# Rows of the relative biases built on eight partitions in the first stage, and the band mask written by memsets, in a streaming encoder step

## The chip, the cores and the metric

One core of a Trainium2 chip runs the whole program. The metric is the device time of one execution in microseconds (us), here the median of three runs of the kernel before. TensorE is the matrix engine, VectorE, ScalarE and GpSimd compute on rows, SyncE issues most DMAs. In the profile they are PE (PEld for its weight loads), DVE, ACT, POOL and SP; a "q" behind the name marks an instruction of the engine's queue, such as a DMA issue.

## What is computed

One layer of a hybrid encoder for 1024 prompt frames (8 tiles of 128 rows) and 8 x 16 sample frames (a ninth tile): projections, chunk-band softmax attention with a learned bias by clipped distance, retention, a merge, a two-level mixture of experts and an embedding gate. What the change touches is the bias of the attention:

```python
def rel_bias_block(table, n_q, n_k, offset):
    dist = jnp.arange(n_q)[:, None] + offset - jnp.arange(n_k)[None, :]
    idx = jnp.clip(dist, -REL_CLIP, REL_CLIP) + REL_CLIP
    return table[:, idx].astype(F32)

# per chunk of 64 queries, over its own and the 8 chunks before
bias = rel_bias_block(table, CHUNK, band, WINDOW_A)
s = jnp.einsum('bqhd,bkhd->bhqk', q, k).astype(F32) * (HEAD_DIM_A ** -0.5) + bias[None]
p = jax.nn.softmax(s, axis=-1)
```

The table has 8 heads (HA) and 257 distances (2 * CLIP + 1).

## The kernel before

The work goes through stages that are separated by barriers of all engines: ab (attention projections, called a, and then retention, called b, which overlap), b2 (the retention of the sample tile), c (band attention, with products of the remaining projections "hosted" between its own), and then the merge, the experts and the embedding. Each engine's list of instructions is written out by hand; waits on semaphores order them between engines.

**Stage a** loops over nine tiles of 128 rows. SyncE first issues x of tile 0, six pieces of w_in (1024 KB each, L446), x of tile 1, three gains (L450), two panels of w_in for stage b (2048 KB each, in rows of 2048 B, L399), and then tile by tile x of tile t+2 (L439) and the stores of the results. ScalarE squares and scales x (L499, L501; `normalize`), splits the six weight pieces into a high half (L513) and evicts q and k (L520, L523). VectorE makes the low halves (L562), clears two buffers (L591, L592) and takes the sum of squares further (L541); GpSimd raises it to the power -1/2 (L428). TensorE transposes the normalized x of tile t+1 (L605) between the second and the third projection of tile t, and multiplies (L160 to L162, three products for a split pair).

**Stage b2** works on the one sample tile. SyncE loads the stage's tables, then the keys and values of stage c and the first hosted weights (L873), and stores the states (L978). ScalarE builds the biases: it loads the reversed table onto all 128 partitions (L985), loads the band mask (L986), copies the first column 511 times and then the table (L989, L990) into `skewed`, rows of 768 for each head, stores these from 128 partitions to scratch in DRAM (L992), and splits the first hosted weights (L878). It loads the scratch back with a row pitch of 767 (L996), so that partition p finds its row shifted by p: this is the bias of 128 queries against 640 keys for 8 heads, `c.bias`, 128x5120. GpSimd adds the mask to it (L1011): -1e30 for the first 64 queries against the last 64 keys, and for the last 64 queries against the first 64 keys. VectorE updates the states of the 8 samples (L1035) and then makes the low halves of the first hosted weights, two pieces of 128x2048 (L883). TensorE makes the products of the retention (L1059 to L1071).

**Stage c** begins with SyncE's load of q of tile 0 (L1138) and of rows for the hosted products; TensorE multiplies q by the keys (L1376); VectorE scales and adds `c.bias` (L1221) after a wait on `bias_ready`.

A DMA from ScalarE's queue is on DMA queue q10, one from SyncE's on q1; both use the same 16 DMA engines.

Of the kernel before, what the change touches and what calls it, by code (L numbers as in the profile page):

```python
# [8 lines left out]
ALU = mybir.AluOpType  # L9
# [3 lines left out]
P = 128  # L13
# [8 lines left out]
BAND = 512  # L22
# [144 lines left out]
def shape_constants():  # L167
# [16 lines left out]
    c["kdec_s"] = own[:, :, None] * ks[:, None, :]  # L184
    q, k = i[:, None], np.arange(NKB * P)[None, :]
    c["band"] = np.where((q < 64) & (k >= 576) | (q >= 64) & (k < 64), NEG, 0.0)
    c["halfneg"] = np.full((P, 16), -0.5)
# [151 lines left out]
def stage_ab(c):  # L339
# [20 lines left out]
    ssq, ms, rstd = work.take(2), work.take(2), work.take(2)  # L360
    vs = c.at(KV + 8 * 1024, 2, WA)
    c.rounded("a_x", hx)

# [56 lines left out]
    with nc.Block() as block:  # L420
# [14 lines left out]
        def _(sp):  # L435
            def load(t, b):
                if not (isinstance(t, int) and t == 0):
                    sp.wait_ge(*xn_ready(t - 2))
                sp.dma_start(x[:, b, :], row(c.i["x_all"], t)).then_inc(*x_in.inc(b))  # L439
# [14 lines left out]
            for n in range(1, 6):  # L454
                load_weights(n)
            load(1, 1)
            load_gain(c.g_ffn, "norm_ffn_g", c.consts_in)
            load_gain(c.g_ple, "norm_ple_g", c.consts_in)
# [35 lines left out]
        def _(act):  # L494
# [20 lines left out]
            def tile(t, b, ahead):  # L515
# [8 lines left out]
                if ahead or t == NT - 2:  # L524
                    hi(t + 1, 1 - b)
                if isinstance(t, int) and t == NT - 3:
                    panel_hi(act, 0)
                if isinstance(t, int) and t == NT - 1:
# [4 lines left out]
            hi(0, 0)  # L533
            weights_hi(range(1, 6))
            in_pairs(act, NT, tile, peel=3)

# [384 lines left out]
def stage_b2(c):  # L921
# [30 lines left out]

    table, skewed = c.at(WORK + 2 * QKB, HA, 2 * CLIP + 1), c.at(R2 + 6 * 1024, HA, SKEW)
    c.bias, band = c.at(WORK + 2 * QKB, HA, NKB * P), c.at(WORK + 2 * QKB + HA * NKB * P, NKB * P)
    table_in, skewed_done, skew_stored, bias_in = (nc.alloc_semaphore(f"b2_{n}") for n in ("table_in", "skewed_done", "skew_stored", "bias_in"))
    c.bias_ready = nc.alloc_semaphore("bias_ready")
# [4 lines left out]
    with nc.Block() as block:  # L961
# [21 lines left out]
        @block.scalar  # L983
        def _(act):
            act.dma_start(table, c.i["rel_reversed"].unsqueeze(0).to_broadcast([P, HA, 2 * CLIP + 1])).then_inc(table_in, 16)  # L985
            act.dma_start(band, c.const("band")).then_inc(bias_in, 16)  # L986
            act.wait_ge(table_in, 16)
            far = BAND - 1
            nc.scalar.activation(skewed[:, :, 0:far], table[:, :, 0:1].to_broadcast([P, HA, far]), ACT.Copy).then_inc(skewed_done, 1)  # L989
            nc.scalar.activation(skewed[:, :, far:SKEW], table, ACT.Copy).then_inc(skewed_done, 1)  # L990
            act.wait_ge(skewed_done, 2)
            act.dma_start(c.skew.rearrange("h (p n) -> p h n", p=P), skewed).then_inc(skew_stored, 16)  # L992
            for k in range(0, KD, 4):
                H.split_hi(act, 0, k, k + 4)
            act.wait_ge(skew_stored, 16)
            act.dma_start(c.bias, bass.AP(tensor=c.skew.tensor, offset=P - 1, ap=[[SKEW - 1, P], [P * SKEW, HA], [1, NKB * P]])).then_inc(  # L996
                bias_in, 16)
            act.wait_ge(bias_in, 32)

        @block.gpsimd  # L1000
        def _(pool):
# [6 lines left out]
            nc.gpsimd.tensor_tensor(rstd, ms, c.half[:, 0:HB], ALU.pow).then_inc(*rstd_ready.inc)  # L1008
            pool.wait_ge(bias_in, 32)

            nc.gpsimd.tensor_tensor(c.bias, c.bias, band.unsqueeze(1).to_broadcast([P, HA, NKB * P]), ALU.add).then_inc(c.bias_ready, 1)  # L1011

# [66 lines left out]
def stage_c(c):  # L1079
# [50 lines left out]
    with nc.Block() as block:  # L1130
# [83 lines left out]
        def _(dve):  # L1214
            dve.wait_ge(c.bias_ready, 1)

# [1589 lines left out]
```

## Time and profile before

| | us |
|---|---|
| median of 3 runs (2199.24 to 2209.74) | 2201.95 |
| the profiled execution, its own time | 2205.8 |
| span of that execution | 2204.0 |
| TensorE (PE) busy | 1979.6 (90%) |
| VectorE (DVE) busy | 1136.3 (52%) |
| ScalarE (ACT) busy | 871.5 (40%) |
| GpSimd (POOL) busy | 242.1 (11%) |

The span runs from the first to the last instruction of one execution. Busy shares are means over stages with different limits. In a timeline each row has its start and busy time, and in brackets how long the engine had been idle before it and what ended the wait. Stage a begins at 0, stage b2 lies between about 440 and 511, stage c begins at about 514.

### The profile page before, as it was taken

The page shows a single profiled execution, that of the slowest core. Times are in us where ns is not written, and L with a number is a line of the kernel's source. Part 1 is how long each engine was busy: PE and PEld are TensorE (multiplying, and loading weights), DVE is VectorE, ACT ScalarE, POOL GpSimd, SP SyncE. Part 2 cuts the span into 40 slices and gives each one's busy share as a digit, 9 for nine tenths or more (in the row PEclk, how much of TensorE's full clock was granted, in tenths as well). Part 3 has the DMA queues.
Part 4 walks back from the last instruction along what each step waited for, and adds up shares of the span by engine and source line. Part 5 has one row for each costly group of instructions (what it writes and reads, how often), then busy time and mean ns, then how long its engine had stood idle before and what let it go on. Part 6 is the DMA issues. An engine that isn't in the chain of part 4 may idle for free. (4 is left out here: it accounts for less than half of the span.)

```text
span 2204.0 us, 26565 instructions
## 1 busy us (share of the span) xinstructions
PE 1979.6 (90%) x9564; PEld 1614.8 (73%) x9564; DVE 1136.3 (52%) x1347; ACT 871.5 (40%) x1014; POOL 242.1 (11%) x232
## 2 busy tenths in 40 slices
PE   6999999965999999997998992799999999993887
PEld 5888888854877888865887881677777777772776
DVE  4234333333223233215444334799999999984443
ACT  4232000011333333324222110677777777763443
POOL 0000111122000000001221000100000000002232
PEclk9999999977999999998999995899999999996999
DMA  8445111297787554583333326699999999984231
GB/s 297 157 148 213 62 62 56 79 338 252 243 294 258 205 196 148 167 312 124 129 128 124 114 106 247 225 389 393 393 392 395 394 393 393 392 312 162 81 121 70
DMA packets 190915, 494.03 MB, mean 224 GB/s; under 512 B 16513, under 2 KB 32385, under 8 KB 180353
## 3 DMA queue, kind: packets, MB, share of 16 engines
q1 hardware_dynamic: 180128, 457.69, 56.9%
q0 software_dynamic: 7200, 26.22, 3.2%
q10 hardware_dynamic: 3520, 9.25, 1.1%
q8 instruction: 41, 0.67, 0.1%
q14 instruction: 26, 0.21, 0.0%
HBM read 402.94 MB, written 90.18 MB: 224 GB/s over the span
## 5 line engine op out<-in xcount | busy, mean ns | idle before, releaser
L2324 DVE TENSOR_TENSOR expert_w_rounded<-arena,expert_w_rounded 128x2048 fp32r<-128x2048 f32 x192 | 431.0, 2286 | 47.3 <-ACT expert_w_rounded L2281 47.3
L2281 ACT ACTIVATE expert_w_rounded<-arena 128x2048 fp32r<-128x2048 f32 x192 | 360.1, 1912 | 60.2 <-PE psum L162 38.7
L160 PE MATMUL psum<-expert_w_rounded,expert_x_rounded 128*128 128x512 f32 x768 | 311.0, 405 | 35.6 <-DVE expert_x_rounded L2337 28.4
L162 PE MATMUL psum<-expert_w_rounded,expert_x_rounded 128*128 128x512 f32 x768 | 302.3, 394 | 0.0
L161 PE MATMUL psum<-expert_w_rounded,expert_x_rounded 128*128 128x512 f32 x768 | 302.3, 394 | 0.0
L160 PEld LDWEIGHTS psum<-expert_w_rounded,expert_x_rounded 128*128 128x128 f32 x768 | 146.0, 190 | 76.6 <-issue 38.1
L160 PE MATMUL psum<-host_w_rounded,host_x_rounded 128*128 128x512 f32 x432 | 188.9, 437 | 6.9 <-DMA host_x_rounded<-hx_scratch 3.9
L162 PE MATMUL psum<-host_w_rounded,host_x_rounded 128*128 128x512 f32 x432 | 171.3, 397 | 0.0
L161 PE MATMUL psum<-host_w_rounded,host_x_rounded 128*128 128x512 f32 x432 | 170.2, 394 | 0.0
L162 PEld LDWEIGHTS psum<-expert_w_rounded,expert_x_rounded 128*128 128x128 f32 x768 | 145.9, 190 | 31.4
L161 PEld LDWEIGHTS psum<-expert_w_rounded,expert_x_rounded 128*128 128x128 f32 x768 | 146.2, 190 | 27.7
L1221 DVE SCALAR_TENSOR_TENSOR arena<-psum,arena 128x640 f32<-128x640 f32 (+4 forms) x64 | 42.1, 658 | 201.6 <-PE psum L1376 201.6
L1301 ACT ACTIVATE arena<-arena 128x640 f32<-128x640 f32 (+4 forms) x64 | 44.6, 697 | 246.3 <-DVE arena L1224 246.2
L160 PE MATMUL psum<-b_w_rounded,b_x_rounded 128*128 128x512 f32 x288 | 115.4, 401 | 0.2 <-DVE b_w_rounded L418 0.2
L162 PE MATMUL psum<-b_w_rounded,b_x_rounded 128*128 128x512 f32 x288 | 112.3, 390 | 0.0
L161 PE MATMUL psum<-b_w_rounded,b_x_rounded 128*128 128x512 f32 x288 | 112.2, 389 | 0.0
L160 PEld LDWEIGHTS psum<-host_w_rounded,host_x_rounded 128*128 128x128 f32 x432 | 82.2, 190 | 25.7 <-DMA host_x_rounded<-hx_scratch 5.7
L689 ACT ACTIVATE arena<-psum 128x512 f32<-128x512 f32 x18 | 10.8, 598 | 226.7 <-PE psum L162 226.7
L162 PEld LDWEIGHTS psum<-host_w_rounded,host_x_rounded 128*128 128x128 f32 x432 | 81.8, 189 | 18.9
L161 PEld LDWEIGHTS psum<-host_w_rounded,host_x_rounded 128*128 128x128 f32 x432 | 82.5, 191 | 16.0 <-issue 1.9
L160 PE MATMUL psum<-a_w_rounded,a_x_rounded 128*128 128x512 f32 x216 | 87.8, 406 | 5.7 <-DVE a_w_rounded L562 5.7
L160 PE MATMUL psum<-ple_w_rounded,ple_x_rounded 128*128 128x512 f32 x180 | 75.8, 421 | 15.8 <-DVE ple_x_rounded L2634 15.8
(296 smaller groups left out, 3623.3 us busy)
## 6 DMA issues: line engine op xcount, KB each, us to landing
arena<-w_gate_e SPq DMA_DIRECT2D x32, 2048.0 KB
arena<-w_up_e SPq DMA_DIRECT2D x32, 2048.0 KB, 10.6
arena<-w_down_e SPq DMA_DIRECT2D x32, 2048.0 KB, 9.4
host_x_rounded<-hx_scratch SPq DMA_DIRECT2D x54, 1024.0 KB, 5.3
y_scratch<-arena SPq DMA_DIRECT2D x49, 512.0 KB, 9.8
arena<-w_in SPq DMA_DIRECT2D x10, 2048.0 KB, 10.5
z_scratch<-arena SPq DMA_DIRECT2D x54, 256.0 KB, 4.8
arena<-x_all SPq DMA_DIRECT2D x18, 512.0 KB, 4.6
```

The source lines that it names most:

```text
L160: nc.tensor.matmul(out, x_hi, w_hi, start=first, stop=False)
L161: nc.tensor.matmul(out, x_hi, w_lo, start=False, stop=False)
L162: return nc.tensor.matmul(out, x_lo, w_hi, start=False, stop=last)
L689: nc.scalar.activation(v[:, b, h * BANK:(h + 1) * BANK], ps[:, 2 + h, :], ACT.Copy).then_inc(*bv_out.inc)
L1221: nc.vector.scalar_tensor_tensor(S[:, h % 2, 0:n], s_cols[:, 0:n], SCALE, c.bias[:, h, NKB * P - n:], ALU.mult, ALU.add).then_inc(*s_out.inc)
L1301: nc.scalar.activation(Pr[:, h % 2, 0:n], S[:, h % 2, 0:n], ACT.Exp, bias=nmax[:, h:h + 1], accum_out=rsum[:, t % 2, h:h + 1]).then_inc(*p ...
L2281: nc.scalar.activation(c.exact(his[n][:, half, :]), halves[b][n][:, half, :], ACT.Copy).then_inc(*w_hi_ready[n].inc)
L2324: nc.vector.tensor_tensor(c.exact(raw), raw, c.high(his[n][:, half, :]), ALU.subtract).then_inc(*w_lo_ready[n].inc)
```

## The change

The table is now loaded by SyncE in stage a, onto eight partitions, one for each head. ScalarE makes the two copies there, on eight partitions, behind the weight pieces and ahead of tile 1, and issues the store of `skewed` with each row repeated 128 times by a stride of zero. It waits for that store before it splits panel 0 in tile 6, since `skewed` lies where that panel's high half goes. In b2 ScalarE begins with the load of the biases. The constant mask, its load and the addition are gone; GpSimd writes -1e30 into the two corners. VectorE waits for both memsets ahead of stage c.

```diff
--- before.py
+++ after.py
@@ -182,8 +182,6 @@
     ks = np.exp(log_g[None, :] * (DEC_S - 1.0 - i[:, None] % DEC_S))
     own = (i[:, None] // DEC_S == np.arange(DEC_B)[None, :])
     c["kdec_s"] = own[:, :, None] * ks[:, None, :]
-    q, k = i[:, None], np.arange(NKB * P)[None, :]
-    c["band"] = np.where((q < 64) & (k >= 576) | (q >= 64) & (k < 64), NEG, 0.0)
     c["halfneg"] = np.full((P, 16), -0.5)
     c["before"] = (i[:, None] < i[None, :])
     c["ones"] = np.ones((P, P))
@@ -359,6 +357,8 @@
     q, k, kT = work.take(WA), work.take(2, WA), work.take(2, FA, P)
     ssq, ms, rstd = work.take(2), work.take(2), work.take(2)
     vs = c.at(KV + 8 * 1024, 2, WA)
+    table, skewed = c.at(KV, 2 * CLIP + 1, parts=HA), c.at(KV + 512, SKEW, parts=HA)
+    table_in, skewed_done, skew_stored = (nc.alloc_semaphore(f"a_{n}") for n in ("table_in", "skewed_done", "skew_stored"))
     c.rounded("a_x", hx)
 
     r = Stage(nc, "b")
@@ -454,6 +454,7 @@
             for n in range(1, 6):
                 load_weights(n)
             load(1, 1)
+            sp.dma_start(table, c.i["rel_reversed"]).then_inc(table_in, 16)
             load_gain(c.g_ffn, "norm_ffn_g", c.consts_in)
             load_gain(c.g_ple, "norm_ple_g", c.consts_in)
             load_gain(c.g_ret, "ret_norm_g", c.consts_in)
@@ -524,6 +525,7 @@
                 if ahead or t == NT - 2:
                     hi(t + 1, 1 - b)
                 if isinstance(t, int) and t == NT - 3:
+                    act.wait_ge(skew_stored, 16)
                     panel_hi(act, 0)
                 if isinstance(t, int) and t == NT - 1:
                     act.wait_ge(*xT_done(t))
@@ -532,6 +534,12 @@
             weights_hi([0])
             hi(0, 0)
             weights_hi(range(1, 6))
+            far = BAND - 1
+            act.wait_ge(table_in, 16)
+            nc.scalar.activation(skewed[:, 0:far], table[:, 0:1].to_broadcast([HA, far]), ACT.Copy).then_inc(skewed_done, 1)
+            nc.scalar.activation(skewed[:, far:SKEW], table, ACT.Copy).then_inc(skewed_done, 1)
+            act.wait_ge(skewed_done, 2)
+            act.dma_start(c.skew.rearrange("h (p n) -> h p n", p=P), skewed.unsqueeze(1).to_broadcast([HA, P, SKEW])).then_inc(skew_stored, 16)
             in_pairs(act, NT, tile, peel=3)
 
         @block.vector
@@ -950,9 +958,8 @@
 
 
 
-    table, skewed = c.at(WORK + 2 * QKB, HA, 2 * CLIP + 1), c.at(R2 + 6 * 1024, HA, SKEW)
-    c.bias, band = c.at(WORK + 2 * QKB, HA, NKB * P), c.at(WORK + 2 * QKB + HA * NKB * P, NKB * P)
-    table_in, skewed_done, skew_stored, bias_in = (nc.alloc_semaphore(f"b2_{n}") for n in ("table_in", "skewed_done", "skew_stored", "bias_in"))
+    c.bias = c.at(WORK + 2 * QKB, HA, NKB * P)
+    bias_in = nc.alloc_semaphore("b2_bias_in")
     c.bias_ready = nc.alloc_semaphore("bias_ready")
 
     def state_banks(n):
@@ -982,20 +989,10 @@
 
         @block.scalar
         def _(act):
-            act.dma_start(table, c.i["rel_reversed"].unsqueeze(0).to_broadcast([P, HA, 2 * CLIP + 1])).then_inc(table_in, 16)
-            act.dma_start(band, c.const("band")).then_inc(bias_in, 16)
-            act.wait_ge(table_in, 16)
-            far = BAND - 1
-            nc.scalar.activation(skewed[:, :, 0:far], table[:, :, 0:1].to_broadcast([P, HA, far]), ACT.Copy).then_inc(skewed_done, 1)
-            nc.scalar.activation(skewed[:, :, far:SKEW], table, ACT.Copy).then_inc(skewed_done, 1)
-            act.wait_ge(skewed_done, 2)
-            act.dma_start(c.skew.rearrange("h (p n) -> p h n", p=P), skewed).then_inc(skew_stored, 16)
+            act.dma_start(c.bias, bass.AP(tensor=c.skew.tensor, offset=P - 1, ap=[[SKEW - 1, P], [P * SKEW, HA], [1, NKB * P]])).then_inc(
+                bias_in, 16)
             for k in range(0, KD, 4):
                 H.split_hi(act, 0, k, k + 4)
-            act.wait_ge(skew_stored, 16)
-            act.dma_start(c.bias, bass.AP(tensor=c.skew.tensor, offset=P - 1, ap=[[SKEW - 1, P], [P * SKEW, HA], [1, NKB * P]])).then_inc(
-                bias_in, 16)
-            act.wait_ge(bias_in, 32)
 
         @block.gpsimd
         def _(pool):
@@ -1006,9 +1003,11 @@
                                         kdec[:, n, :].unsqueeze(2).to_broadcast([P, HB, DK]), ALU.mult).then_inc(*km_ready.inc)
             pool.wait_ge(*ms_ready(0))
             nc.gpsimd.tensor_tensor(rstd, ms, c.half[:, 0:HB], ALU.pow).then_inc(*rstd_ready.inc)
-            pool.wait_ge(bias_in, 32)
-
-            nc.gpsimd.tensor_tensor(c.bias, c.bias, band.unsqueeze(1).to_broadcast([P, HA, NKB * P]), ALU.add).then_inc(c.bias_ready, 1)
+            pool.wait_ge(bias_in, 16)
+            pool.wait_ge(*rstd_ready(0))
+            nc.gpsimd.memset(c.bias[0:64, :, 576:], NEG).then_inc(c.bias_ready, 1)
+            pool.wait_ge(c.bias_ready, 1)
+            nc.gpsimd.memset(c.bias[64:P, :, 0:64], NEG).then_inc(c.bias_ready, 1)
 
         @block.vector
         def _(dve):
@@ -1212,7 +1211,7 @@
 
         @block.vector
         def _(dve):
-            dve.wait_ge(c.bias_ready, 1)
+            dve.wait_ge(c.bias_ready, 2)
 
             def head(t, h):
                 n = blocks(t) * P
```

The instructions of ScalarE (engine ACT) at the beginning of stage a, before:

```order
L501 ACTIVATE arena<-arena 128x1024
L513 ACTIVATE a_w_rounded<-arena 128x2048
L508 ACTIVATE a_x_rounded<-arena 128x512 x2
L513 ACTIVATE a_w_rounded<-arena 128x2048 x5
L144 UNCONDITIONAL_BRANCH
L144 ISA
L497 ISA
L499 ACTIVATE arena<-arena 128x1024
L500 REGISTER_ALU
L501 ACTIVATE arena<-arena 128x1024
L518 ISA
```

and with the change (a_w_rounded are the weight pieces, arena is all other SBUF):

```order
L502 ACTIVATE arena<-arena 128x1024
L514 ACTIVATE a_w_rounded<-arena 128x2048
L509 ACTIVATE a_x_rounded<-arena 128x512 x2
L514 ACTIVATE a_w_rounded<-arena 128x2048 x5
L539 ACTIVATE arena<-arena 8x511
L540 ACTIVATE arena<-arena 8x257
L542 DMA bias_skew_scratch<-arena 1024x1x768
L144 UNCONDITIONAL_BRANCH
L144 ISA
L498 ISA
```

Three instructions, two copies on 8 partitions and a DMA of 1024 rows of 768, stand between the last weight piece and the loop that begins with tile 1's square.

The DMAs of SyncE (engine SP) at the beginning of stage a, with the change:

```order
L446 DMA arena<-w_in 128x4x512
L450 DMA arena<-norm_mix_g 128x8x1
L446 DMA arena<-w_in 128x4x512 x5
L439 DMA arena<-x_all 128x1024
L457 DMA arena<-rel_reversed 8x257
L450 DMA arena<-norm_ffn_g 128x8x1
L450 DMA arena<-norm_ple_g 128x8x1
L450 DMA arena<-ret_norm_g 128x8x1
L399 DMA arena<-w_in 128x8x512 x2
```

The load of the table, 8x257, stands behind x of tile 1 and ahead of the gains and the two panels; before, the second x_all row was followed by the gains at once.

The instructions of GpSimd (engine POOL) from stage b2 to the first of stage c, before:

```order
L115 ISA x2
L1000 UNCONDITIONAL_BRANCH
L1002 MEMSET arena 128x4608
L1005 TENSOR_TENSOR arena<-arena 128x512 x8
L1008 TENSOR_TENSOR arena<-arena 128x4
L1011 TENSOR_TENSOR arena<-arena 128x5120
L961 UNCONDITIONAL_BRANCH
L1208 UNCONDITIONAL_BRANCH
L1210 MEMSET arena 128x1024
L1526 TENSOR_TENSOR arena<-arena 128x1024
```

and with the change:

```order
L115 ISA x2
L997 UNCONDITIONAL_BRANCH
L999 MEMSET arena 128x4608
L1002 TENSOR_TENSOR arena<-arena 128x512 x8
L1005 TENSOR_TENSOR arena<-arena 128x4
L1008 MEMSET arena 64x8x64
L1010 MEMSET arena 64x8x64
L968 UNCONDITIONAL_BRANCH
L1207 UNCONDITIONAL_BRANCH
L1209 MEMSET arena 128x1024
L1525 TENSOR_TENSOR arena<-arena 128x1024
```

The addition of 128x5120 is gone, and two memsets of 64x8x64 stand in its place, behind the 128x4 instruction that makes rstd.

## Rows read from the trace of the kernel before

**Rows 1.** The page: span, and busy time of each engine

```profile
span 2204.0 us, 26565 instructions
...
PE 1979.6 (90%) x9564; PEld 1614.8 (73%) x9564; DVE 1136.3 (52%) x1347; ACT 871.5 (40%) x1014; POOL 242.1 (11%) x232
```

**Rows 2.** Timeline, TensorE, start of stage c: start us, busy us, engine, line [idle before <-releaser]

```profile
517.24 0.76 PE L1376 MATMUL psum<-arena 128*128 128x128 f32 x2 [22.70 <-DMA arena<-qz_scratch]
...
520.29 0.63 PE L161 MATMUL psum<-host_w_rounded,host_x_rounded 128*128 128x512 f32 x1
...
524.10 0.39 PE L161 MATMUL psum<-host_w_rounded,host_x_rounded 128*128 128x512 f32 x1
```

**Rows 3.** Timeline, VectorE, end of b2 and start of c

```profile
495.90 15.25 DVE L883 TENSOR_TENSOR host_w_rounded<-arena,host_w_rounded 128x2048 fp32r<-128x2048 f32 x2
```

**Rows 4.** Line L883 between 490 and 515 us: duration ns min/median/max

```profile
L883 DVE TENSOR_TENSOR host_w_rounded<-arena,host_w_rounded x2: 2285/7666/13047, 495.9 to 498.1; 128x2048 fp32r<-128x2048 f32 x2
```

**Rows 5.** Timeline, GpSimd, end of b2 and start of c

```profile
496.56 12.45 POOL L1011 TENSOR_TENSOR arena<-arena 128x5120 f32<-128x5120 f32 x1 [17.94 <-DMA arena<-bias_skew_scratch]
...
511.43 0.95 POOL L1210 MEMSET arena<- 128x1024 f32 x1 [2.43 <-POOLq L961]
```

**Rows 6.** Timeline, SyncE's DMA issues, end of b2 and start of c

```profile
481.91 14.68 SPq L978 DMA_DIRECT2D state_s<-arena  x8
...
513.88 0.35 SPq L1138 DMA_DIRECT2D arena<-qz_scratch  x1
```

**Rows 7.** Windows: us, busy us (instructions) of each engine, PEclk, DMA share, GB/s

```profile
502.00:504.00 2.00, 0.00 (x0) 0.00 (x0) 2.00 (x1) 0.00 (x0) 2.00 (x1) 0.50 0.13 45
```

**Rows 8.** Timeline, TensorE's transposes of tiles 0 and 2 in stage a

```profile
7.67 1.94 PE L605 MATMUL psum<-arena 128*128 128x128 f32 x8 [7.67 <-ACT arena L501]
...
52.58 1.03 PE L605 MATMUL psum<-arena 128*128 128x128 f32 x8
```

**Rows 9.** Timeline, ScalarE, first 50 us

```profile
4.36 1.06 ACT L499 ACTIVATE arena<-arena 128x1024 f32<-128x1024 f32 x1 [1.05 <-DMA arena<-x_all]
...
23.74 1.92 ACT L513 ACTIVATE a_w_rounded<-arena 128x2048 fp32r<-128x2048 f32 x1 [0.77 <-DMA arena<-w_in]
...
25.57 1.04 ACT L499 ACTIVATE arena<-arena 128x1024 f32<-128x1024 f32 x1
...
40.24 1.06 ACT L499 ACTIVATE arena<-arena 128x1024 f32<-128x1024 f32 x1 [4.27 <-DMA arena<-x_all]
...
47.36 0.60 ACT L520 ACTIVATE arena<-psum 128x512 f32<-128x512 f32 x1 [1.73 <-PE psum L162]
```

**Rows 10.** Timeline, ScalarE and its DMA issues, start of b2

```profile
453.78 3.61 ACT L989 ACTIVATE arena<-arena 128x4088 f32<-128x4088 f32 x1 [13.53 <-DMA arena<-rel_reversed]
457.30 1.91 ACT L990 ACTIVATE arena<-arena 128x2056 f32<-128x2056 f32 x1
459.24 0.39 ACTq L992 DMA_DIRECT2D bias_skew_scratch<-arena  x1
```

**Rows 11.** Timeline, SyncE's DMA issues in stage a

```profile
14.96 0.56 SPq L450 DMA_DIRECT2D arena<-norm_ffn_g  x1
...
24.81 1.21 SPq L399 DMA_DIRECT2D arena<-w_in  x2
...
26.40 1.28 SPq L439 DMA_DIRECT2D arena<-x_all  x1
```

**Rows 12.** Timeline, VectorE, tile 1's sum of squares

```profile
30.59 0.15 DVE L541 TENSOR_SCALAR arena<-arena 128x1 f32<-128x1 f32 x1 [0.24 <-DVE arena L592]
```

**Rows 13.** DMA queues between 461 and 463 us: packets, MB, share of 16 engines

```profile
q10 hardware_dynamic: 19, 0.06, 8.7%
```

**Rows 14.** DMA queues between 465 and 467 us

```profile
q10 hardware_dynamic: 161, 0.49, 60.9%
q1 hardware_dynamic: 161, 0.32, 41.7%
```

**Rows 15.** DMA queues between 27.5 and 40.3 us

```profile
DMA packets 2195, 5.10 MB, mean 399 GB/s; under 512 B 48, under 2 KB 48, under 8 KB 2123
```

## The prediction

> **What bounds the kernel now.** The page comes first: TensorE is busy for 90% of a span of 2204.0 us [rows 1], so only a place where it stands idle, or a place where the change makes it idle, can move the time. The change touches two such places, and I read each engine's timeline there.
>
> The first is the end of stage b2. TensorE waits 22.70 us before its first product of stage c [rows 2]. VectorE is what ends late: its last two instructions there, the low halves of two 128x2048 weight pieces, take 15.25 us together from 495.90 on [rows 3]. They are one kind and one shape, yet one took 2285 ns and the other 13047 [rows 4]. GpSimd's addition of the band mask ran from 496.56 to 509.01 [rows 5]; the slow one ended 2.1 us after it, which is about one whole fast instruction. So it was held back until the addition was over. SyncE then issues the first load of stage c at 513.88, 2.73 us after VectorE's end at 511.15 [rows 6]. The DMA engines had been quiet since about 502 [rows 7], so no transfer ends this stretch.
>
> The second is the beginning. The tiles of stage a run back to back on TensorE: its transposes for tile 2 start at 52.58 without any idle time [rows 8]. Their input, x of tile 2, arrived at 40.24, when ScalarE's wait of 4.27 us ended [rows 9]. For tile 0 the way from there to the transposes took 7.67 - 4.36 = 3.3 us [rows 8, 9]. So x of tile 2 has 52.58 - 3.3 - 40.24 = 9.0 us to spare, and tile 2 is the first tile whose x is issued behind the big panels.
>
> **The change, part by part.**
>
> *The mask.* The addition of 128x5120 (12.45 us) and the 320 KB load of the mask go. Two memsets of 64x8x64 take their place, half a partition range and half the elements of the memset of 128x1024 that took 0.95 us [rows 5]: under 1 us each, behind the rstd instruction near 478, long before VectorE's last two subtractions. The second of these should then take 2.285 us as the first does: 13.047 - 2.285 = **10.8 us less** [rows 4]. What is late next is still VectorE, at 500.4; TensorE, GpSimd and ScalarE are through, and SyncE's last store is issued by 496.6 [rows 6]. Stage c's first load then goes out near 503, when even in the old trace the transfers were nearly over [rows 7]. I take the 10.8 us whole.
>
> *ScalarE's work in b2.* The load of 1028 KB, the two copies of 3.61 and 1.91 us and the 3072 KB store go [rows 10]; nobody waits for ScalarE there but for the weight pieces, and VectorE takes those up only at 495.90. The 2560 KB load of the biases moves to the front, where the 1028 KB load stood. Both share the engines with the stage's tables; price nothing, and 1 us each way for the range.
>
> *SyncE's table load.* A load of 8 rows of 1028 B goes in between the load of x for tile 1 and the gains [rows 11]. It puts about 0.56 us of issue time, as the gain's issue has, ahead of the gains, the panels and x of tile 2; that comes out of the 9.0 us. The data should be there when ScalarE comes at 25.66, since ScalarE did not wait there for x of tile 1 either [rows 9].
>
> *ScalarE's new work in a.* Copies of 8x511 and 8x257 stand behind the last weight piece and ahead of tile 1's square. A copy of 128x512 takes 0.60 us [rows 9], so these take 0.6 and some 0.4, and the DMA issue 0.39 [rows 10]: about 1.6 us with the wait between them. The square ended at 26.7; VectorE takes its sum up only at 30.59, behind its own memsets [rows 12]. 3.9 us of cover against 1.6: nothing. If VectorE were free earlier, it would cost the 1.6.
>
> *The 3 MB store, now in a.* It is issued at about 27 and, as in b2 where only 19 of its packets had started by 463 after an issue at 459.24 [rows 10, 13], moves data from about 30.3 on. SyncE's queue has just been given two panels of 2048 KB and x of tile 2 [rows 11]. Rows 14 show how two queues share the engines: packet for packet, 161 against 161 in 2 us, although one kind has 3072 B and the other 2048. So x of tile 2 lands only after as many packets of the store as there are of the panels ahead of it. Panels and x are 2 x 1024 + 128 = 2176 packets, 136 for each of 16 engines; at 399 GB/s from 27.5 on [rows 15] some 34 are through at 30.3, so about 100 are left. The access pattern gives each head's row of SBUF 128 packets. If eight engines carry the store, each has 128 of its packets, and 100/128 = 0.78 of the store must pass before x.
>
> How long is the store? Lower end: at full rate, 3.15 MB at 410 GB/s is 8 us. Upper end: 128 partitions together gave 410 GB/s, 3.2 GB/s each, and the source now has eight; at their old share the store takes 3.15 MB / 25.6 GB/s = 123 us. No row shows a large transfer from few partitions. The nearest is still that share, since one engine serves eight partitions' worth; I take twice its rate, 61 us, because more than one engine can read from them at once. Then x lands at 30.3 + 0.78 x 61 + 1.0 = 79, the transposes start at 82.3 instead of 52.58, and TensorE **stalls 29.7 us**. Restarting costs it more: in the pause before stage c the granted clock had gone to 0.50 [rows 7], 1.2 of 2.4 GHz, and after it its products took 0.63 us each until 524.10, where they went to 0.39 [rows 2]; ten of them at 0.43 instead of 0.23 us apart are **2.0 us**. Nothing later gives the stall back, since from tile 2 on the stage is paced by TensorE.
>
> The Trainium skill (SBUF — State Buffer, Door 1: The DMA port swizzle) says that DMA bandwidth depends on how many of 16 ports the partitions reach, 27.2 GB/s each, and partitions 0 to 7 reach two. By that rule the store takes, as an estimate, 58 us, and the stall would be 27 us; no run here shows it yet.
>
> **Sum.** -10.8 + 29.7 + 2.0 = +20.9 us. The profiled execution took 2205.8 us, 1.8 around its span, and would take 2226.7. The median of the three runs is 2201.95, 3.85 lower, within their spread; on that basis I say **2223**.
>
> **Rivals.**
> - *The store holds nobody up* (0.30). SyncE's packets overtake the store's while those wait for their source, or the store is quick and spread over 16 engines: then 64 packets of 0.12 us each (161 packets take 60.9% of 16 x 2 us [rows 14]) add 7.7 us, less than the 9.0 to spare. Only the 10.8 us are left: 2191, with 1 to 2 us each way. For it speaks that no row shows one queue held up by another's slow packets; against it, that the alternation in rows 14 is exact. It decides as soon as x of tile 2 lands before 49.3. This is the faster side.
> - *Eight engines at full rate* (0.13). 100 packets of 0.12 us add 12 us to x: 3 us of stall and up to 2 of slow clock, net -6: 2196. The skill's page DMA: Bandwidth & Descriptors (How many engines (k)) gives eight engines for dimensions of 8 and 1024, and this is where that rule alone would lead.
> - *The store at the old share per partition*, the tail of the forecast: 123 us put x at 127, stall 78, net +69: 2271. I give it 0.05 of the forecast's 0.57.
> - *The mask was not what held VectorE.* Then the 10.8 us stay and the forecast becomes 2234. The sizes in rows 4 and the end 2.1 us behind GpSimd leave it 0.03, inside the forecast.
>
> **How the numbers follow.** The forecast has 0.57. Its own range is 2208 (store of 40 us or so) to 2242 (85 us: x at 97.6, stall 48, net +39.5). The whole range must reach down to the first rival: 2190 to 2242, leaving out the tail above and half of the fastest case. A measurement of this kernel can tell about 0.5%, 11 us. The first rival lies at that border: 0.16 faster, 0.14 same. The second is same, 0.13, and 0.01 of the forecast: same 0.28. Slower 0.56.
>
> **What would show it.** The second 128x2048 subtraction at 2.3 us, and SyncE's first load of stage c 10 to 11 us nearer to the last state update. In stage a: the store landing 50 to 70 us after its issue, ScalarE's wait for x of tile 2 ending near 79, TensorE idle some 30 us ahead of tile 2's transposes. If x lands before 49, the forecast is wrong and the time is near 2191. If x is late but the store has landed by 50, it was the second rival.

## The result, and the profile after

| us | before | after |
|---|---|---|
| median of 4 runs each, side by side | 2202.46 (2199.24 to 2209.74) | 2231.93 (2226.49 to 2235.72) |
| profiled execution, its own time | 2205.8 | 2226.49 |
| its span | 2204.0 | 2224.6 |

The change makes the kernel slower: the ratio is 1.0122, with a 95% interval of 1.0099 to 1.0145. The profiled execution of after is the fastest of its four, so the spans differ by 20.6 us while the medians differ by 29.5. This is the page of after, with its head and its queues:

```profile
span 2224.6 us, 26566 instructions
...
PE 1976.3 (89%) x9564; PEld 1612.4 (72%) x9564; DVE 1125.7 (51%) x1347; ACT 866.5 (39%) x1014; POOL 231.0 (10%) x233
...
q10 hardware_dynamic: 3224, 7.86, 1.7%
```

Against [rows 1], VectorE has 10.6 us less work, GpSimd 11.1 and ScalarE 5.0, and TensorE has the same 9564 products, 3.3 us shorter in sum. All engines do the same or less, and the program takes longer, so the time is in waits. The queue of ScalarE's DMAs, q10, moves fewer bytes than before (7.86 MB against 9.25 MB in 3520 packets, 1.1% of the engines' time) and occupies the engines for longer.

**Stage a.** The timeline of ScalarE and of its DMA issues in after:

```profile
25.63 0.61 ACT L539 ACTIVATE arena<-arena 8x511 f32<-8x511 f32 x1
26.14 0.40 ACT L540 ACTIVATE arena<-arena 8x257 f32<-8x257 f32 x1
26.57 1.32 ACTq L542 DMA_DIRECT2D bias_skew_scratch<-arena  x1
...
74.84 1.06 ACT L500 ACTIVATE arena<-arena 128x1024 f32<-128x1024 f32 x1 [38.80 <-DMA arena<-x_all]
...
86.15 1.15 ACT L509 ACTIVATE a_x_rounded<-arena 128x512 fp32r<-128x512 f32 x2 [7.19 <-DMA hx_scratch<-a_x_rounded]
...
100.97 1.06 ACT L500 ACTIVATE arena<-arena 128x1024 f32<-128x1024 f32 x1 [13.67 <-DMA arena<-x_all]
```

The two copies took 0.61 and 0.40 us, and the store was issued at 26.57. x of tile 2 came at 74.84; it came at 40.24 in [rows 9]. ScalarE then waits for two more things of SyncE's queue: the store of tile 0's split rows, into whose buffer tile 2's are to go (7.19 us), and x of tile 3 (13.67 us). TensorE's transposes of the tiles 2 to 5 in after:

```profile
78.11 1.96 PE L613 MATMUL psum<-arena 128*128 128x128 f32 x8 [25.36 <-ACT arena L502]
...
104.24 1.92 PE L613 MATMUL psum<-arena 128*128 128x128 f32 x8 [4.75 <-ACT arena L502]
...
124.17 1.04 PE L613 MATMUL psum<-arena 128*128 128x128 f32 x8
...
142.44 1.04 PE L613 MATMUL psum<-arena 128*128 128x128 f32 x8
```

and those of the tiles 2 to 4 in before, of which the first is the second line of [rows 8]:

```profile
70.83 1.03 PE L605 MATMUL psum<-arena 128*128 128x128 f32 x8
...
89.07 1.03 PE L605 MATMUL psum<-arena 128*128 128x128 f32 x8
```

Tile 2 begins 78.11 - 52.58 = 25.5 us late, tile 3 104.24 - 70.83 = 33.4, tile 4 124.17 - 89.07 = 35.1. From tile 4 on the distance is 18.3 us as before, and b2 begins 35.2 us late as well (GpSimd's first memset there at 482.64 instead of 447.41). So the whole loss arises between 53 and 124 us: 25.5 to the first stall, 7.9 between tiles 2 and 3 (4.75 of waiting, the rest slow clock), and 1.7 after the second stall.

The clock is in the windows of after (us, busy us and instructions of PE, PEld, DVE, ACT, POOL, then PEclk, DMA share, GB/s):

```profile
53.00:78.00 25.00, 0.00 (x0) 0.00 (x0) 0.15 (x1) 2.31 (x4) 0.55 (x1) 0.57 0.62 136
```

TensorE did nothing in these 25 us, and the granted clock was 0.57 on average; in before the same stretch had TensorE busy throughout at 1.00. When it went on, its products took 0.63 us each, and 0.40 only from 84.02 on:

```profile
80.30 0.63 PE L161 MATMUL psum<-a_w_rounded,a_x_rounded 128*128 128x512 f32 x1
...
84.02 0.40 PE L161 MATMUL psum<-a_w_rounded,a_x_rounded 128*128 128x512 f32 x1
```

What the queues did meanwhile, in after between 44 and 48 us (packets, MB, share of 16 engines):

```profile
q10 hardware_dynamic: 60, 0.18, 41.4%
q1 hardware_dynamic: 109, 0.21, 13.4%
```

60 packets took 0.414 x 16 x 4 us = 26.5 us of engine time, 0.44 us each. The same 3072 B took 0.121 us in [rows 14], where they came from 128 partitions. And from 31 us to 73.8, just before x of tile 2 was there:

```profile
q10 hardware_dynamic: 723, 2.22, 40.5%
```

723 of the store's 1024 packets, 71% of it, passed ahead of x. The share stays near 40% of 16 engines, as it should if eight carry the store and each also serves SyncE's packets (the number of engines is inferred; the trace doesn't name them). The whole store, between 31 and 99 us:

```profile
q10 hardware_dynamic: 1032, 3.15, 37.7%
```

It lasted 68 us, and over all of it a packet took 0.377 x 16 x 68 / 1032 = 0.40 us. SyncE itself was held up too; its issues in after:

```profile
26.50 8.56 SPq L439 DMA_DIRECT2D arena<-x_all  x1
35.33 3.62 SPq L469 DMA_DIRECT2D hx_scratch<-a_x_rounded  x1
...
55.82 3.52 SPq L439 DMA_DIRECT2D arena<-x_all  x1
```

The issue of x of tile 2 took 8.56 us against 1.28 in [rows 11], and x of tile 3 was only issued at 55.82 instead of 44.43.

**Stage b2.** VectorE's last rows there, and GpSimd's, in after:

```profile
530.14 1.42 DVE L1034 SCALAR_TENSOR_TENSOR arena<-arena,psum 128x256 f32<-128x256 f32 x4 [0.32 <-PE psum L1070]
531.47 4.49 DVE L891 TENSOR_TENSOR host_w_rounded<-arena,host_w_rounded 128x2048 fp32r<-128x2048 f32 x2
```

```profile
516.01 0.52 POOL L1008 MEMSET arena<- 64x512 f32 x1
516.59 0.52 POOL L1010 MEMSET arena<- 64x512 f32 x1
```

The two subtractions take 4.49 us together instead of 15.25 [rows 3]. SyncE's first load of stage c and TensorE's first product then follow:

```profile
538.75 0.35 SPq L1137 DMA_DIRECT2D arena<-qz_scratch  x1
```

```profile
542.20 0.77 PE L1375 MATMUL psum<-arena 128*128 128x128 f32 x2 [12.09 <-DMA arena<-qz_scratch]
```

TensorE's wait fell from 22.70 us [rows 2] to 12.09. It came to stage c at 542.20 instead of 517.24, 25.0 us late: 35.2 from stage a less 10.3 from b2. By the end of the program the difference had shrunk to 20.6. Most of these 4 us went at the end of stage c and behind it: the same group of TensorE's products (L1435 and L1434) starts at 930.62 in before and 955.74 in after, 25.1 us apart, and a later product (L161) at 1043.03 and 1064.68, 21.7 apart. TensorE's waits in this stretch are alike, but the granted clock is 0.90 in before (955 to 1043) and 0.94 in after (980.4 to 1064.6). The change touches nothing there, and it is one execution against one.

### The profile page after: what moved, and what is told of

Same layout as the page of the kernel before. It is cut to its first block and busy times, and to the rows that moved or that the text cites. A ratio compares the mean times of both kernels' runs of the same rounds, so it can differ in the third digit from the quotient of the medians.

```text
span 2224.6 us, 26566 instructions
## 1 busy us (share of the span) xinstructions
PE 1976.3 (89%) x9564; PEld 1612.4 (72%) x9564; DVE 1125.7 (51%) x1347; ACT 866.5 (39%) x1014; POOL 231.0 (10%) x233
## 3 DMA queue, kind: packets, MB, share of 16 engines
q10 hardware_dynamic: 3224, 7.86, 1.7%
## 5 line engine op out<-in xcount | busy, mean ns | idle before, releaser
L161 PE MATMUL psum<-expert_w_rounded,expert_x_rounded 128*128 128x512 f32 x768 | 302.4, 394 | 0.0
L161 PE MATMUL psum<-host_w_rounded,host_x_rounded 128*128 128x512 f32 x432 | 169.6, 392 | 0.0
L161 PEld LDWEIGHTS psum<-expert_w_rounded,expert_x_rounded 128*128 128x128 f32 x768 | 146.5, 191 | 27.9
L161 PE MATMUL psum<-b_w_rounded,b_x_rounded 128*128 128x512 f32 x288 | 112.2, 389 | 0.0
L697 ACT ACTIVATE arena<-psum 128x512 f32<-128x512 f32 x18 | 10.8, 598 | 226.7 <-PE psum L162 226.7
L161 PEld LDWEIGHTS psum<-host_w_rounded,host_x_rounded 128*128 128x128 f32 x432 | 82.1, 190 | 15.9 <-issue 1.9
L160 PE MATMUL psum<-ple_w_rounded,ple_x_rounded 128*128 128x512 f32 x180 | 73.8, 410 | 16.7 <-DVE ple_x_rounded L2633 16.7
```

Source lines behind the costliest of these rows:

```text
L160: nc.tensor.matmul(out, x_hi, w_hi, start=first, stop=False)
L161: nc.tensor.matmul(out, x_hi, w_lo, start=False, stop=False)
L697: nc.scalar.activation(v[:, b, h * BANK:(h + 1) * BANK], ps[:, 2 + h, :], ACT.Copy).then_inc(*bv_out.inc)
```

## The experiments

All but one of them start from the changed kernel. Their medians stand beside runs of the kernel before on the same chip: 2204.25 us (18 runs) for the first four, 2206.37 (19 runs) for the others.

**1. The mask alone.** The kernel before, with its own bias stores in b2, and the two memsets in place of the addition.

```diff
-            act.dma_start(band, c.const("band")).then_inc(bias_in, 16)
...
-            nc.gpsimd.tensor_tensor(c.bias, c.bias, band.unsqueeze(1).to_broadcast([P, HA, NKB * P]), ALU.add).then_inc(c.bias_ready, 1)
...
+            pool.wait_ge(*rstd_ready(0))
+            nc.gpsimd.memset(c.bias[0:64, :, 576:], NEG).then_inc(c.bias_ready, 1)
+            pool.wait_ge(c.bias_ready, 1)
+            nc.gpsimd.memset(c.bias[64:P, :, 0:64], NEG).then_inc(c.bias_ready, 1)
...
```

> The kernel before with the mask's half of the change alone: memsets in the corners, no mask load, no addition; the biases are still built on 128 partitions in stage b2. If GpSimd's addition is what held VectorE, the two last 128x2048 subtractions of b2 take 4.5 to 4.6 us together instead of 15.25, and the time is 10 to 11 us below the kernel before: 2191 to 2193. If VectorE was held by something else there (a DMA, ScalarE's high halves), the second still takes 13 us and the time stays at 2202.

Measured: 2195.80 us in 6 runs, ratio 0.9951 (0.9934 to 0.9969), that is 10.8 us less by the ratio and 8.4 by the medians (the time itself lies 3 us above the expected range, and the kernel before was 2 us slower here than the 2202 that it was reckoned from). VectorE's row:

```profile
492.29 4.49 DVE L883 TENSOR_TENSOR host_w_rounded<-arena,host_w_rounded 128x2048 fp32r<-128x2048 f32 x2
```

The first term of the sum holds. In this run the memsets are at 494.41 and 494.99, inside VectorE's two subtractions, since the biases still come late; they do no harm there, which experiment 7 takes up.

**2. The rows on all 128 partitions.** Each head's row is built 16 times, on the partitions 16h to 16h+15, and each of these stores it 8 times. ScalarE's instructions and the bytes of the store stay the same.

```diff
...
-            sp.dma_start(table, c.i["rel_reversed"]).then_inc(table_in, 16)
+            sp.dma_start(table, bass.AP(tensor=c.i["rel_reversed"].tensor, offset=0, ap=[[2 * CLIP + 1, HA], [0, 16], [1, 2 * CLIP + 1]])).then_inc(table_in, 16)
...
-            act.dma_start(c.skew.rearrange("h (p n) -> h p n", p=P), skewed.unsqueeze(1).to_broadcast([HA, P, SKEW])).then_inc(skew_stored, 16)
+            act.dma_start(c.skew.rearrange("h (j i n) -> (h j) i n", j=16, n=SKEW), skewed.unsqueeze(1).to_broadcast([P, 8, SKEW])).then_inc(skew_stored, 16)
```

> The changed kernel with the same eight rows on all 128 partitions: partition 16h+j holds the row of head h and is stored eight times, in the same 1024 packets of 3072 B to the same places. ScalarE's two copies are as long as on eight partitions. If the few source partitions make the store slow, it now passes in under 15 us beside the panels, x of tile 2 lands at 46 to 50, TensorE does not stop in stage a, and the time is 2190 to 2195, 37 below the changed kernel. If the early store costs because of its 3 MB or because of ScalarE's new work, whatever its source, x is as late as in the changed kernel (74.8) and the time stays near 2232.

Measured: 2196.68 us in 6 runs, ratio 0.9964 (0.995 to 0.9977), 1.7 us above the expected range. ScalarE's copies and its wait for x of tile 2:

```profile
25.70 0.63 ACT L539 ACTIVATE arena<-arena 128x511 f32<-128x511 f32 x1
...
49.47 1.06 ACT L500 ACTIVATE arena<-arena 128x1024 f32<-128x1024 f32 x1 [14.17 <-DMA arena<-x_all]
```

and the queues between 36 and 40 us:

```profile
q10 hardware_dynamic: 322, 0.99, 60.9%
q1 hardware_dynamic: 329, 0.66, 42.6%
```

Here 322 packets took 0.609 x 16 x 4 / 322 = 0.121 us each, and the whole store was through by 47. x came 9.2 us later than in [rows 9], where the 9.0 us to spare had been worked out; TensorE's transposes of tile 2 waited 1.73 us. So the loss of the change is not that the store is early, nor its bytes, but the eight partitions it reads from.

**3. Eight partitions, 18 apart.** Built as in 2, but each head's row is stored from one partition, 18h. There are as many source partitions as in the change, and the same packets.

```diff
...
-            act.dma_start(c.skew.rearrange("h (p n) -> h p n", p=P), skewed.unsqueeze(1).to_broadcast([HA, P, SKEW])).then_inc(skew_stored, 16)
+            act.dma_start(c.skew.rearrange("h (p n) -> h p n", p=P), bass.AP(tensor=skewed.tensor, offset=skewed.offset, ap=[[18 * ARENA, HA], [0, P], [1, SKEW]])).then_inc(skew_stored, 16)
```

> As the changed kernel, with the store read again from eight partitions only, but from partitions 0, 18, 36 and so on to 126 instead of 0 to 7 (the rows are made on 128). Theory A, what counts is where the partitions lie: each packet takes 0.12 us as in the kernel before, eight engines pass 128 each in 16 us, x of tile 2 lands at 50 to 55 and the time is 2191 to 2198. Theory B, what counts is how few rows are read (a row gives 6 GB/s wherever it lies), or that only eight engines carry the store: the store takes 60 us or more again, x lands near 75 and the time stays near 2232. The Trainium skill (SBUF - State Buffer, Door 1: The DMA port swizzle) has 16 ports, chosen by bits of the partition number; these eight partitions lie on eight of them, partitions 0 to 7 on two. That page would have theory A right.

Measured: 2200.86 us in 10 runs, ratio 0.9983 (0.997 to 0.9997), 3 us above the range of theory A, whose price per packet and landing of x (50 to 55) came true. ScalarE's waits for x of the tiles 2 and 3, and the queues between 36 and 40 us:

```profile
51.26 1.06 ACT L500 ACTIVATE arena<-arena 128x1024 f32<-128x1024 f32 x1 [15.37 <-DMA arena<-x_all]
...
62.51 1.06 ACT L500 ACTIVATE arena<-arena 128x1024 f32<-128x1024 f32 x1 [5.24 <-DMA arena<-x_all]
```

```profile
q1 hardware_dynamic: 441, 1.09, 74.3%
q10 hardware_dynamic: 161, 0.49, 30.4%
```

161 packets, half as many as in 2, at 0.304 x 16 x 4 / 161 = 0.121 us: eight engines, each packet as fast as from all 128 partitions. The store was through by 60.2. TensorE's transposes of the tiles 2 and 3:

```profile
54.53 1.09 PE L613 MATMUL psum<-arena 128*128 128x128 f32 x8 [2.12 <-ACT arena L502]
...
72.83 1.03 PE L613 MATMUL psum<-arena 128*128 128x128 f32 x8
```

TensorE waited 2.12 us for tile 2, and for tile 3 not at all: ScalarE's 5.24 us cost nothing. That x of tile 3 was late here and not in 2 fits the store: x was issued at 45.06, with 15 us of the store to come, and in 2 at 42.65, with 4. The intervals of 2 and 3 overlap, so the times show no difference between them. Neither the number of source partitions nor that of the engines made the store slow, but where the partitions lie.

**4. The panels from GpSimd's queue.** The store stays as the change has it; the two panels of 2048 KB leave SyncE's queue, so that nothing large stands ahead of x of tile 2.

```diff
+            pool.wait_ge(w_in[5], 16)
+            load_panel(pool, 0)
+            load_panel(pool, 1)
...
-            load_panel(sp, 0)
-            load_panel(sp, 1)
```

> The changed kernel with its slow store as it is, but the two panels that stand ahead of x of tile 2 on SyncE's queue are issued by GpSimd, once the last weight piece is in. The bytes are the same. If x was late because about 100 packets of the panels ahead of it each wait for one packet of the store, x now waits for some 8 to 16 rounds only and lands at 32 to 40, the first long stall goes, the later ones (the store of the split rows, x of tile 3) go or shrink, and the time is 2191 to 2205. If x was late because the engines were full, it still lands near 75 and the time stays near 2232.

Measured: 2213.34 us in 5 runs, ratio 1.0046 (1.0029 to 1.0062). Half of the expectation failed. TensorE's transposes of the tiles 2 and 3, and ScalarE's later waits:

```profile
50.57 1.03 PE L614 MATMUL psum<-arena 128*128 128x128 f32 x8
...
79.71 1.97 PE L614 MATMUL psum<-arena 128*128 128x128 f32 x8 [10.73 <-ACT arena L503]
```

```profile
76.44 1.06 ACT L501 ACTIVATE arena<-arena 128x1024 f32<-128x1024 f32 x1 [23.17 <-DMA arena<-x_all]
...
90.41 1.15 ACT L510 ACTIVATE a_x_rounded<-arena 128x512 fp32r<-128x512 f32 x2 [9.86 <-DMA hx_scratch<-a_x_rounded]
...
104.80 1.06 ACT L501 ACTIVATE arena<-arena 128x1024 f32<-128x1024 f32 x1 [13.24 <-DMA arena<-x_all]
```

The stall at tile 2 is gone, as expected. But the slow store then holds x of tile 3 (23.17 us), the store of tile 1's split rows, whose buffer tile 3's need (9.86), and x of tile 4 (13.24). TensorE stops for 10.73 us at tile 3, 2.72 before tile 3's products and 2.80 at tile 4. I had looked at one transfer of SyncE's queue; the store holds whatever is next on it until it is through.

**5. Sixteen partitions, 0 to 15.** Each row is built twice, and each copy is stored 64 times. By the share below, 16 engines carry the store.

```diff
...
-            act.dma_start(c.skew.rearrange("h (p n) -> h p n", p=P), skewed.unsqueeze(1).to_broadcast([HA, P, SKEW])).then_inc(skew_stored, 16)
+            act.dma_start(c.skew.rearrange("h (j i n) -> (h j) i n", j=2, n=SKEW), skewed.unsqueeze(1).to_broadcast([16, 64, SKEW])).then_inc(skew_stored, 16)
```

> The changed kernel with the rows on partitions 0 to 15, each stored 64 times, in the same 1024 packets. Theory A (where the partitions lie): 16 engines carry the store, and the slow packets of 0.42 us stay as slow if four engines still share one way out of the same partitions, but each has only 64 of them: the store takes 27 to 30 us instead of some 64, x of tile 2 lands at 60 to 66, TensorE stops 10 to 16 us in front of tile 2, and the time is 2206 to 2214. If eight engines were the limit (theory B's second form), packets take 0.12 us now, x lands below 50 and the time is 2196.

Measured: 2212.65 us in 6 runs, ratio 1.0031 (1.0016 to 1.0046). The queues between 40 and 44 us, and TensorE's transposes of tile 2:

```profile
q10 hardware_dynamic: 125, 0.38, 85.4%
q1 hardware_dynamic: 125, 0.26, 16.4%
```

```profile
67.24 1.97 PE L613 MATMUL psum<-arena 128*128 128x128 f32 x8 [13.90 <-ACT arena L502]
```

The two queues alternate packet for packet, 125 to 125, although one packet takes 0.437 us and the other 0.084. Twice the engines at the same 0.44 us per packet make a store half as long (over by 61, after 30 us instead of 68; x came at 63.97), and twice as many partitions 0 to 15 are worth less than eight that lie apart.

**6. Eight partitions, 16 apart.** As 3, with 16 in place of 18.

```diff
-... ap=[[18 * ARENA, HA], [0, P], [1, SKEW]] ...
+... ap=[[16 * ARENA, HA], [0, P], [1, SKEW]] ...
```

> As the kernel that stored from partitions 18 apart, but from partitions 0, 16, 32 to 112: again eight rows and eight engines. Theory A: what counts is a pattern of the partition number and not the distance, so this spacing need not be as good as 18. If every distance of 16 or more is free, a packet of the store takes 0.12 us, as with 18, and the time is 2196 to 2201. The Trainium skill (SBUF - State Buffer, Door 1: The DMA port swizzle) puts these eight on four ports, two on each; by that page a packet takes about 0.23 us and the time lies between: 2200 to 2212.

Measured: 2210.75 us in 8 runs, ratio 1.0027 (1.0009 to 1.0044); x of tile 2 came at 60.05. The queue between 40 and 44 us:

```profile
q10 hardware_dynamic: 118, 0.36, 37.1%
```

That is 0.20 us a packet, between the 0.121 of partitions 18 apart and the 0.44 of neighbours. Over the whole store (27.9% of 16 engines between 32 and 73.7 us, 1031 packets) it is 0.18, against 0.40 in the change. The number of partitions, of engines and of bytes is the same in 3, in 6 and in the change. The Trainium skill (SBUF — State Buffer, Door 1: The DMA port swizzle) has a table of which partitions share one of 16 ports. By it, eight partitions 18 apart reach eight ports, 16 apart four, and 0 to 7 two; 0 to 15 reach four, for twice the engines, so that in both of the last cases four engines fall to a port. At its 27.2 GB/s a port would pass 3072 B in 0.113 us, and with one, two or four engines to a port that makes 0.11, 0.23 and 0.45 us (estimates from the page). The measured 0.121 and 0.44 agree, and so does the 0.437 of experiment 5. The 0.20 (0.18 over the whole store) lies below its 0.23, and the 0.40 over the whole store of the change below its 0.45; why was not looked into. The order of the three is the page's.

**7. Memsets beside VectorE's subtractions.** Three memsets of 128x4608 on GpSimd, of a buffer that nobody reads any more, begin together with the two subtractions. The question is what in the old addition had held VectorE.

```diff
+            pool.wait_ge(c.bias_ready, 2)
+            pool.wait_ge(*o_done(0))
+            pool.wait_ge(*st_out(0, HB * DEC_B))
+            for n in range(3):
+                nc.gpsimd.memset(qm, 0.0).then_inc(zeroed, 1)
+                pool.wait_ge(zeroed, n + 2)
```

> The changed kernel with three memsets of 128x4608 (3.9 us each) by GpSimd at the end of stage b2, put beside VectorE's last two 128x2048 subtractions; they clear a buffer that nothing reads any more. If VectorE is held back by any GpSimd instruction on SBUF, as it was by the addition, the two subtractions take 12 to 16 us instead of 4.5. If it is held only by one that reads SBUF, they take 4.5 to 4.7 us beside the memsets. The stage then ends with GpSimd, some 8 us later than without them.

Measured: 2241.76 us in 2 runs, ratio 1.0159 (1.0136 to 1.0182); the slow store of the change is in it as well. VectorE and GpSimd:

```profile
534.29 4.49 DVE L891 TENSOR_TENSOR host_w_rounded<-arena,host_w_rounded 128x2048 fp32r<-128x2048 f32 x2
```

```profile
534.52 11.94 POOL L1015 MEMSET arena<- 128x4608 f32 x3 [14.60 <-DVE arena L1040]
```

For 4.26 of VectorE's 4.49 us GpSimd was writing beside it, and it took what it takes alone. GpSimd being busy, or writing, is not what holds VectorE.

**8. The addition kept, with early biases.** The kernel of experiment 2 with the mask, its load and its addition as before.

```diff
...
+            act.dma_start(band, c.const("band")).then_inc(bias_in, 16)
...
-            nc.gpsimd.memset(c.bias[0:64, :, 576:], NEG).then_inc(c.bias_ready, 1)
-            pool.wait_ge(c.bias_ready, 1)
-            nc.gpsimd.memset(c.bias[64:P, :, 0:64], NEG).then_inc(c.bias_ready, 1)
+            nc.gpsimd.tensor_tensor(c.bias, c.bias, band.unsqueeze(1).to_broadcast([P, HA, NKB * P]), ALU.add).then_inc(c.bias_ready, 1)
```

> The kernel with the rows on all partitions, but with the mask as before: loaded, and added by GpSimd in one instruction of 128x5120. Since the biases are there early now, the addition starts behind rstd, near 480, and runs beside VectorE's state updates, which read one operand from PSUM and one from SBUF. If GpSimd's addition holds VectorE only when both of its operands are in SBUF, the updates keep their 0.42 us each, the last two subtractions take 4.5 us, and the time is that of the kernel with the memsets, 2194 to 2199. If it holds any VectorE instruction, the updates are some 12 us late and the time is 2203 to 2210.

Measured: 2195.58 us in 6 runs, ratio 0.9944 (0.9927 to 0.9961). GpSimd, and VectorE beside and behind it:

```profile
480.84 11.07 POOL L1011 TENSOR_TENSOR arena<-arena 128x5120 f32<-128x5120 f32 x1
```

```profile
480.73 1.90 DVE L335 TENSOR_SCALAR arena<-psum,arena 128x256 f32<-128x256 f32 x4 [1.13 <-POOL arena L1008]
482.55 2.72 DVE L1035 SCALAR_TENSOR_TENSOR arena<-arena,psum 128x256 f32<-128x256 f32 x8
...
497.97 4.49 DVE L893 TENSOR_TENSOR host_w_rounded<-arena,host_w_rounded 128x2048 fp32r<-128x2048 f32 x2
```

The addition now runs from 480.84 to 491.91, beside scalings and state updates that take one operand from PSUM. The 1.90 and 2.72 us are those of after without an addition beside them (1.90 and 2.73). VectorE is not held, and no cost of the mask shows although it is still added. The Trainium skill (SBUF — State Buffer, Who interferes with whom) says that VectorE's instructions with two SBUF inputs contend with those of GpSimd that read SBUF. Experiments 7 and 8 agree: one takes away GpSimd's reading, the other VectorE's second SBUF input, and either is enough.

## Why the prediction was right

The forecast was 2223 us with 2190 to 2242 around it, and slower as the likeliest outcome; 2231.93 lies inside it, and the case that carried the forecast is the one that happened. The sum of +20.9 us next to the +20.6 of the two profiled executions looks better than it is: a first stall 4.3 us too long stood against a second that was left out, and 4 us were made good behind b2 at a higher clock. By the medians the change cost 29.5 us, by the ratio 26.9. By its own steps:

- *The mask, -10.8 us.* The second subtraction fell to the 2.285 us of the first [rows 4], as 4.49 us for both shows. b2, from its start to TensorE's first product of c, became 10.3 us shorter here, and experiment 1 has 10.8 by its ratio. The reason given, that GpSimd's addition held VectorE, is shown by experiments 1 and 8, and 7 narrows it down to an addition that reads SBUF.
- *The bias work out of b2, nothing.* No gain of it shows: experiment 2 is at 0.9964 and experiment 1, which leaves the store in b2, at 0.9951, with overlapping intervals. The tables of b2 were not free of it. With the 2560 KB load ahead of them VectorE took up the first of them 10.55 us after the stage's start (493.19) instead of 8.9 (456.31), 1.7 us later against the 1 us that stood in the range.
- *SyncE's table load.* The issue took 0.38 us, and x of tile 2 was issued at 26.50 instead of 26.40: 0.1 us of the 9.0.
- *ScalarE's new work in a, nothing.* 0.61 and 0.40 us as worked out. The issue of the store took 1.32 us instead of 0.39, and tile 1's square ended at 29.36, still ahead of VectorE at 30.66.
- *How long the store is, 61 us.* This was the boldest number, a choice within 8 to 123 us. The store lasted 68 us, and it landed some 72 after its issue, just past the 50 to 70 that were to show it. Up to x the rate was the chosen one: in 42.8 us 723 packets passed, 90 for each of eight engines, one per 0.474 us, and 128 of them at that rate make 60.7 us; the other 301 took 25 us instead of 18. That the size came out so near was luck, for the chosen reason, twice the old share per partition, is not what sets it: 3, 5 and 6 show that the price hangs on where the partitions lie. (The 410 GB/s it started from are both queues together [rows 14]; the share per partition holds all the same, since 16 packets of 3072 B in 0.121 us make 406.) The estimate by the port rule of the Trainium skill (SBUF — State Buffer, Door 1: The DMA port swizzle), 58 us, was about as near and had a reason that 3, 5 and 6 bear out.
- *How much of it passes ahead of x, 0.78.* It was 0.71: 90 packets of each engine and not 100. With the start near 31 instead of 30.3 this puts x at 74.84 instead of 79, and the first stall at 25.4 us instead of 29.7.
- *The slow clock, 2.0 us.* After the pause the products from 80.30 on took 0.63 us and stood 0.43 apart, as in [rows 2], and the transposes took 1.96 us instead of 1.03 [rows 8]. From tile 2's transposes to its later ones (L638, 87.28) it was 9.17 us instead of 6.37: 2.8 us, of which 0.9 are the transposes that I had left out.
- *"Nothing later gives the stall back."* True, but something later added to it. **This is the step that failed**: the prediction followed one transfer of SyncE's queue. Behind x of tile 2 came the stores of tile 0 and x of tile 3, all through the same slow packets, and SyncE's own issues of 3.5 to 8.6 us, so that x of tile 3 was there at 100.97 only. That made a second stall of 4.75 us and 1.7 us more of slow clock. Stage a cost 35.1 us where the sum had 31.7, in spite of the first stall being 4 us shorter.

Of the rivals, *the store holds nobody up* fell with the 38.80 us wait. Its deciding point, x before 49.3, was well chosen: in experiment 2 x came at 49.47 and the time was 2197. *Eight engines at full rate* is experiment 3: the price of its packets was right, its stall was 2.12 us where the rival had 3, and its 2200.86 us are 3.4 below the kernel before, where the rival had 6. The lower end of the forecast's own range doesn't follow from its sum: a store of 40 us puts x at 62.5 and the stall at 13.2, which makes 2206 and not 2208. What stays open is why the end of the store was slower than its beginning.

The best versions are experiments 8 and 1, with 0.9944 and 0.9951, both faster than the kernel before. Their intervals overlap, so one cannot be put ahead of the other. They are two cures of one stall, and doing both, which is experiment 2, shows no more gain.

## What to carry to other kernels

Before a large store is put beside a stream that feeds the bounding engine, work out what one of its packets costs, from the partitions it is read from, and then walk down the other queue past the first transfer, for each of them waits for those packets in turn. Here a row that is wanted many times was better built on all 128 partitions than on eight: the 16 copies of each cost ScalarE nothing (0.63 us against 0.61). Where an instruction of VectorE with two operands in SBUF meets one of GpSimd that reads SBUF, look at their starts and not at their busy shares: here moving GpSimd's addition (8), or writing in place of adding (1), saved the whole 10.8 us by which VectorE had been held.

## What was not expected of the hardware

- The same eight rows of 3072 B cost 0.44, 0.20 or 0.121 us a packet (in windows of 4 us) when they lie 1, 16 or 18 partitions apart. A distance of 16 looks like an even spread and is not.
- While a slow transfer of one queue is under way, the issues of the other engine's DMAs can be long: SyncE's eight between 26.5 and 65 us took 3.5 to 8.6 us each in after, against 0.3 to 2.9 in the same stretch of before. The first of them is no sign of slow packets, though: beside the fast stores of 2 and 3 the issue of x of tile 2 took 6.49 and 6.28 us, and only the later ones were short there (0.3 to 2.0).
